# One decoder layer on one core: x in four column strips, the gate's 16 columns fetched with the first weight group, its second product in fp32r, and the last output tile in two halves

## What was changed

Five things change together.

- x is fetched in four strips of 256 columns (both row tiles at once). TensorE transposes a strip and goes on with products before it transposes the next; half 0 is taken tile by tile, its first k tile rounded by VectorE. The nine warm-up products are split 3, 4, 2 around the transpose of `g_mix` and of strip 0.
- The first group of `w_in` and the 16 gate columns, neighbours in memory, come with one row of 528 columns per k row; half 0 as two k tiles on two queues. They lie in one buffer across raw slots 0 to 3, so half 8 and later ones are loaded once half 3 has been split.
- `positions` is fetched as two rows, transposed by TensorE, and read from PSUM.
- The gate's columns are packed three times as (high, low), so its product comes out as 96 rows; `ga` high and low against `w_gla_a2` high and low, three terms stacked in 96 rows, is then one fp32r product of 256 columns per token tile. The transpose of the gains for later norms moves behind half 7, and the sums over the log gates from behind half 6 to behind half 7.
- At the end the last 256 columns of token tile 1 get a PSUM bank of their own and are computed after the other 256; the sigmoid, product, sum and store of a piece wait for that piece alone.

```diff
-WARM_UP = 9
+WARM_UP = (3, 4, 2)
+STRIP = 256
+STRIPS = D // STRIP
...
+GATE_BANKS = [4, 5, 6, 7, 0]
 
 T_BANK = [4, 4, 0]
+
+
+def strip_place(i, kt):
+    return (2, 0) if (i, kt) == (0, 1) else (T_BANK[i] + kt // 2, kt % 2)
...
-        ga_T = sb("ga_T", [2 * LOWRANK, SEQ])
-        a2 = sb("a2", [2 * LOWRANK, 256])
+        ga_T = sb("ga_T", [GA_ROWS, SEQ], F32R)
+        a2_raw = sb("a2_raw", [GA_ROWS, 256])
+        a2 = sb("a2", [GA_ROWS, 256], F32R)
...
+        raw_g0 = w_raw[:, 0:KT * G0_COLS].rearrange("p (k c) -> p k c", k=KT)
+        w_ga = raw_g0[:, :, 0:LOWRANK]
+        pos_i, pos_rows = angle[0:T, :].bitcast(I32), turns[0:T, :]
+        ga_copies = ga_pack[:, :, 0:GA_ROWS].rearrange("p k (r h l) -> p k r h l", r=3, h=2)
+        w_ga_3 = w_ga[:, :, :].unsqueeze(2).broadcast_to([P, KT, 3, LOWRANK])
...
             def load(v, src):
                 if v >= RAW:
-                    sp.wait_ge(lo_done, v - RAW + 1)
+                    sp.wait_ge(lo_done, max(v - RAW + 1, H_GROUP[1]))
                 nc.sync.dma_start(raw_slot(v, src.shape[1]), src).then_inc(raw_ready[v % RAW], 16)
 
-            def small_loads(j):
-
-                if j == 0:
-                    nc.sync.dma_start(w_ga[:, :, :], w_in[:, C_GA:C_GA + LOWRANK].rearrange("(k p) n -> p k n", p=P)).then_inc(ga_in, 16)
-                if j == 1:
-                    for t in range(T):
-                        nc.sync.dma_start(pos_i[:, t:t + 1], positions[t * P:(t + 1) * P].unsqueeze(1)).then_inc(pos_in, 16)
-                    nc.sync.dma_start(inv_b[:, :], inv_freq.partition_broadcast(P)).then_inc(inv_in, 16)
-                    for t in range(T):
-                        nc.sync.dma_start(p_sb[:, t, :], p[t * P:(t + 1) * P, :]).then_inc(p_in, 16)
-                if j == 2:
-                    nc.sync.dma_start(gain_rows[0:KT, :], g_ffn.rearrange("(k p) -> k p", p=P)).then_inc(rows_in, 16)
-                    nc.sync.dma_start(gain_rows[KT:2 * KT, :], g_gate.rearrange("(k p) -> k p", p=P)).then_inc(rows_in, 16)
-                    for r in range(2):
-                        nc.sync.dma_start(a2[r * LOWRANK:(r + 1) * LOWRANK, :], w_a2).then_inc(a2_in, 16)
-                    nc.sync.dma_start(b_a_b[:, :], b_a.partition_broadcast(P)).then_inc(b_in, 16)
-                if j == 3:
-                    nc.sync.dma_start(g_mq_b[:, :], g_mq.partition_broadcast(P)).then_inc(bc_in, 16)
-                    nc.sync.dma_start(g_mk_b[:, :], g_mk.partition_broadcast(P)).then_inc(bc_in, 16)
-                    nc.sync.dma_start(g_gla_b[:, :], g_gla.partition_broadcast(P)).then_inc(bc_in, 16)
-
+            def load_strip(b):
+                c = slice(b * STRIP, (b + 1) * STRIP)
+                nc.sync.dma_start(h[:, :, c], x[:, c].rearrange("(t p) n -> p t n", p=P)).then_inc(x_in[b], 16)
+
+            load_strip(0)
+            def first_group(k0, kn):
+                return w_in[k0 * P:(k0 + kn) * P, C_GA:C_GA + G0_COLS].rearrange("(k p) n -> p k n", p=P)
+
+            nc.sync.dma_start(raw_g0[:, 0:1, :], first_group(0, 1)).then_inc(first_raw, 16)
+            for b in range(1, STRIPS):
+                load_strip(b)
+                nc.sync.dma_start(raw_g0[:, 2 * b:2 * b + 2, :], first_group(2 * b, 2)).then_inc(raw_ready[b], 16)
+            nc.sync.dma_start(a2_raw[:, :], w_a2.unsqueeze(0).broadcast_to([6, LOWRANK, 256])).then_inc(a2_in, 16)
+            load(H_GROUP[1], cols_half(w_in, 0, GROUP_COLS[1]))
             for t in range(T):
-                nc.sync.dma_start(h[:, t, :], x[t * P:(t + 1) * P, :]).then_inc(x_in[t], 16)
-            for i, n0 in enumerate(GROUP_COLS):
+                nc.sync.dma_start(p_sb[:, t, :], p[t * P:(t + 1) * P, :]).then_inc(p_in, 16)
+            for j in range(1, 4):
+                load(H_GROUP[1] + j, cols_half(w_in, 2 * j, GROUP_COLS[1]))
...
+            for i in range(2, 6):
                 if i == 5:
                     nc.sync.dma_start(g_ple_b[:, :], g_ple.partition_broadcast(P)).then_inc(ple_in, 16)
                     for n in range(2):
                         load(H_PP + n, cols_half(w_pp, 0, n * NW))
                 for j in range(4):
...
+                if (i, b) == (0, 0):
+                    act.wait_ge(first_x_T, 1)
...
+            nc.scalar.dma_start(raw_g0[:, 1:2, :],
+                                w_in[P:2 * P, C_GA:C_GA + G0_COLS].rearrange("(k p) n -> p k n", p=P)).then_inc(raw_ready[0], 16)
+            nc.scalar.dma_start(pos_i[:, :], positions.rearrange("(t p) -> t p", p=P)).then_inc(pos_in, 16)
+            nc.scalar.dma_start(inv_b[:, :], inv_freq.partition_broadcast(P)).then_inc(inv_in, 16)
             nc.scalar.preload_act_table(ACT.Sin)
             act.wait_ge(gains_ready, 1)
             high_transposed(0, 0)
-            split(0)
+            act.wait_ge(raw_ready[0], 16)
+            nc.scalar.activation(w_hi[:, 0, NW:], raw_half(0)[:, 1, :], ACT.Copy).then_inc(hi_done, 1)
             high_transposed(0, 1)
             split(1)
...
+            split(4)
             act.wait_ge(consts, 1)
             nc.scalar.activation(triangles[:, 0, :], tri[:, :], ACT.Copy).then_inc(triangles_ready, 1)
             nc.scalar.activation(triangles[:, 1, :], rest[:, :], ACT.Copy).then_inc(triangles_ready, 1)
+            act.wait_ge(a2_in, 16)
+            nc.scalar.activation(a2[:, :], a2_raw[:, :], ACT.Copy).then_inc(a2_rounded, 1)
             act.wait_ge(ga_done, 1)
-            nc.scalar.activation(ga_T[:, :], ps[0:2 * LOWRANK, 4, 0:SEQ], ACT.Copy).then_inc(ga_copied, 1)
+            nc.scalar.activation(ga_T[:, :], ps[0:GA_ROWS, 4, 0:SEQ], ACT.Copy).then_inc(ga_rounded, 1)
             act.wait_ge(p_T, 1)
-            nc.scalar.activation(p_hi[:, :, :], ps[:, 2, :].rearrange("p (k s) -> p k s", k=2), ACT.Copy).then_inc(p_hi_ready, 1)
-            split(4)
+            nc.scalar.activation(p_hi[:, :, :], ps[:, 6, :].rearrange("p (k s) -> p k s", k=2), ACT.Copy).then_inc(p_hi_ready, 1)
+            split(5)
             act.wait_ge(trig_arg, 1)
             nc.scalar.activation(sin_t[:, :], angle[:, :], ACT.Sin).then_inc(trig_ready, 1)
             nc.scalar.activation(cos_t[:, :], turns[:, :], ACT.Sin).then_inc(trig_ready, 1)
             nc.scalar.preload_act_table_set("natural_log_exp_and_others")
             act.wait_ge(ms_ready, 1)
             rough_rsqrt(rs[:, 0:T], ms[:, 0:T], rough_ready)
-            split(5)
...
+            dve.wait_ge(first_raw, 16)
+            nc.vector.tensor_copy(w_hi[:, 0, 0:NW], raw_half(0)[:, 0, :]).then_inc(first_w_hi, 1)
+            dve.wait_ge(first_act_hi, 1)
+            first_low(0).then_inc(first_act_lo, 1)
+            dve.wait_ge(first_w_hi, 1)
+            nc.vector.tensor_tensor(w_lo[:, 0, 0:NW], raw_half(0)[:, 0, :], w_hi[:, 0, 0:NW].bitcast(F32),
+                                    ALU.subtract).then_inc(first_w_lo, 1)
+            dve.wait_ge(act_hi_ready, 1)
+            first_low(1).then_inc(act_lo_ready, 1)
+            dve.wait_ge(hi_done, 1)
+            nc.vector.tensor_tensor(w_lo[:, 0, NW:], raw_half(0)[:, 1, :], w_hi[:, 0, NW:].bitcast(F32),
+                                    ALU.subtract).then_inc(lo_done, 1)
+            dve.wait_ge(pos_in, 16)
+            nc.vector.tensor_copy(pos_rows[:, :], pos_i[:, :]).then_inc(pos_rows_ready, 1)
             low_transposed(0, 1)
...
+            dve.wait_ge(a2_rounded, 1)
+            lo_rows = slice(2 * LOWRANK, 4 * LOWRANK)
+            nc.vector.tensor_tensor(a2[lo_rows, :], a2_raw[lo_rows, :], a2[lo_rows, :].bitcast(F32), ALU.subtract).then_inc(a2_ready, 1)
             dve.wait_ge(ss_ready, T)
             mean_eps(ms[:, 0:T], ss[:, 0:T], D, ms_ready)
-            dve.wait_ge(gains_T, 2)
-            nc.vector.tensor_copy(gains[:, KT:3 * KT], ps[:, 3, KT:3 * KT]).then_inc(gains_ready, 1)
+            dve.wait_ge(ga_rounded, 1)
+            lo_rows = slice(4 * LOWRANK, GA_ROWS)
+            nc.vector.tensor_tensor(ga_T[lo_rows, :], ps[lo_rows, 4, 0:SEQ], ga_T[lo_rows, :].bitcast(F32), ALU.subtract).then_inc(ga_copied, 1)
+            split(4)
             dve.wait_ge(p_hi_ready, 1)
-            nc.vector.tensor_tensor(p_lo[:, :, :], ps[:, 2, :].rearrange("p (k s) -> p k s", k=2), p_hi[:, :, :].bitcast(F32),
+            nc.vector.tensor_tensor(p_lo[:, :, :], ps[:, 6, :].rearrange("p (k s) -> p k s", k=2), p_hi[:, :, :].bitcast(F32),
                                     ALU.subtract).then_inc(p_lo_ready, 1)
-            split(4)
+            split(5)
             dve.wait_ge(rough_ready, 1)
...
+            for i, (n, t, c0, c1) in enumerate(GATE_PIECES):
+                gt, columns = gate_tmp[:, n, t, c0:c1], slice(n * NW + c0, n * NW + c1)
+                dve.wait_ge(gate_done, i + 1)
+                link(nc.vector.tensor_tensor(gt, gt, e[:, t, columns], ALU.mult))
+                nc.vector.tensor_tensor(gt, gt, h[:, t, columns], ALU.add).then_inc(out_ready, 1)
...
+            def warm_up(n):
+                for _ in range(n):
```

(172 more changed lines are left out.)

46 lines of the change are left out of this document (28 added, 18 removed).

## The program it belongs to

```python
u = rms_norm(h, g_mix)                       # h = x, 256 x 1024
z = u @ w_in                                 # 1024 x 3088
gq, gk, gv, gg, ga, mq, mk, mv = split(z)    # ga: 16 columns
a_pre = ga @ w_gla_a2 + b_gla_a              # 16 -> 256
log_a = log_sigmoid(a_pre) / 16
o_gla = rms_norm(gla_chunked(gq, gk, gv, log_a), g_gla_out) * silu(gg)
q = rope(rms_norm(mq, g_moba_q), positions); k = rope(rms_norm(mk, g_moba_k), positions)
h = h + concat(o_gla, moba_attention(q, k, mv)) @ w_out
h = h + square(relu(rms_norm(h, g_ffn) @ w_up)) @ w_down
gate = sigmoid(rms_norm(h, g_ple_gate) @ w_ple_gate)
out = h + gate * rms_norm(p @ w_ple_proj, g_ple_emb)
```

## Where the time went without the edit

| | before |
|---|---|
| median of 3 runs | 333.47 us (333.3 to 333.83) |
| profiled execution, its own time | 333.71 us |
| its span in the profile | 332.0 us |
| TensorE busy | 324.1 us (98%) |
| VectorE busy | 222.2 us (67%) |
| ScalarE busy | 182.9 us (55%) |
| share of TensorE in the chain that ended last | 96% |

### Profiler output for the unedited kernel

How to read it: one execution, slowest core, us unless ns; L and a number is a source line. 1 busy time by engine, 2 the same in 40 slices (tenths; PEclk the granted TensorE clock), 3 DMA queues, 4 the chain that set the end, 5 groups by cost and what they waited for, 6 DMA issues and landing times.

```text
span 332.0 us, 4702 instructions
## 1 busy us (share of the span) xinstructions
PE 324.1 (98%) x1687; PEld 272.0 (82%) x1687; DVE 222.2 (67%) x318; ACT 182.9 (55%) x258; POOL 23.8 (7%) x33
## 2 busy tenths in 40 slices
PE   6999999999999999999999999999999999999994
PEld 3788888887888889988888888888888888888883
DVE  2788899576885488767547565575465655756853
ACT  3695965578555637645553555355535553645841
POOL 4033540000710000000000000000000000000000
PEclk9999999999999999999999999999999999999999
DMA  7798676743425363765655656657556566560012
GB/s 258 235 393 278 192 246 183 259 134 102 156 84 182 116 182 136 239 197 160 220 196 169 212 190 183 196 157 220 192 177 202 190 191 190 169 204 11 0 44 84
DMA packets 27326, 59.13 MB, mean 178 GB/s; under 512 B 3448, under 2 KB 4528, under 8 KB 27312
## 3 DMA queue, kind: packets, MB, share of 16 engines
q1 hardware_dynamic: 27296, 58.93, 55.2%
q10 hardware_dynamic: 16, 0.00, 0.0%
HBM read 57.88 MB, written 1.05 MB: 178 GB/s over the span
## 4 chain that ended last, share of the span: by engine, by line
PE 96%; DMA 2%; ACT 0%; DVE 0%; SPq 0%; issue 0%; DVEq 0%
PE ps L979 19%; PE ps L983 19%; PE ps L980 19%; PE ps L1247 16%; PE ps L1249 8%; PE ps L1226 4%; PE ps L1001 3%; DMA w_raw<-in_w_in 2%; PE ps L1007 1%; PE ps L1316 1%; PE ps L1315 1%; PE ps L1314 1%; PE ps L1160 1%; PE ps L1084 1%; PE ps L1109 1%; PE ps L1207 1%
## 5 line engine op out<-in xcount | busy, mean ns | idle before, releaser
L863 DVE TENSOR_TENSOR w_lo<-w_raw,w_hi 128x1024 fp32r<-128x1024 f32 x56 | 68.5, 1224 | 57.3 <-ACT w_hi L514 57.1
L514 ACT ACTIVATE w_hi<-w_raw 128x1024 fp32r<-128x1024 f32 x56 | 59.3, 1061 | 75.2 <-PE ps L1249 40.2
L560 DVE TENSOR_TENSOR w_lo<-w_raw,w_hi 128x1024 fp32r<-128x1024 f32 x50 | 62.7, 1264 | 27.6 <-ACT w_hi L305 27.4
L305 ACT ACTIVATE w_hi<-w_raw 128x1024 fp32r<-128x1024 f32 x50 | 52.6, 1058 | 36.1 <-PE ps L983 32.6
L1247 PE MATMUL ps<-act_hl,w_hi 128*128 128x512 f32 x224 | 70.3, 395 | 0.0
L979 PE MATMUL ps<-w_hi,mix_hi 128*128 128x512 f32 x160 | 62.5, 391 | 0.0
L980 PE MATMUL ps<-w_lo,mix_hi 128*128 128x512 f32 x160 | 62.3, 389 | 0.0
L1249 PEld LDWEIGHTS ps<-act_hl,w_lo 128*128 128x128 f32 x224 | 42.1, 188 | 9.9
L983 PE MATMUL ps<-w_hi,mix_lo 128*128 128x512 f32 x160 | 49.9, 389 | 0.0
L1249 PE MATMUL ps<-act_hl,w_lo 128*128 128x256 f32 x224 | 44.0, 278 | 0.0
L979 PE MATMUL ps<-w_hi,act_hl 128*128 128x512 f32 x108 | 43.7, 404 | 0.0
(11 more groups left out here) (223 smaller groups left out, 331.2 us busy)
## 6 DMA issues: line engine op xcount, KB each, us to landing
w_raw<-in_w_up SPq DMA_DIRECT2D x32, 512.0 KB, 4.3
w_raw<-in_w_down SPq DMA_DIRECT2D x32, 512.0 KB, 4.3
w_raw<-in_w_in SPq DMA_DIRECT2D x24, 512.0 KB, 5.5
w_raw<-in_w_out SPq DMA_DIRECT2D x8, 512.0 KB, 3.4
w_raw<-in_w_ple_gate SPq DMA_DIRECT2D x8, 512.0 KB, 4.3
h<-in_x SPq DMA_DIRECT2D x2, 512.0 KB, 3.7
w_raw<-in_w_ple_proj SPq DMA_DIRECT2D x2, 512.0 KB, 4.3
out<-z SPq DMA_DIRECT2D x3, 256.0 KB, 2.0
```

What stands on the lines that cost most here:

```text
L305: nc.scalar.activation(w_hi[:, v % PAIRS, :], w_raw[:, v % RAW, :], ACT.Copy).then_inc(hi_done, 1)
L514: nc.scalar.activation(w_hi[:, v % PAIRS, :], w_raw[:, v % RAW, :], ACT.Copy).then_inc(hi_done, 1)
L560: nc.vector.tensor_tensor(w_lo[:, v % PAIRS, :], w_raw[:, v % RAW, :], w_hi[:, v % PAIRS, :].bitcast(F32), ALU.subtract).then_inc(lo_done, 1)
L863: nc.vector.tensor_tensor(w_lo[:, v % PAIRS, :], w_raw[:, v % RAW, :], w_hi[:, v % PAIRS, :].bitcast(F32), ALU.subtract).then_inc(lo_done, 1)
```

## On the chip

The edit hardly moved the run time (+0.43%).

The changed kernel takes 335.09 us (median of 6 runs, 334.83 to 335.46) against 333.52 us before (6 runs): a ratio of 1.0043, with a 95% interval from 1.0033 to 1.0053. It is slower by 0.43%, some 1.4 us. The profiled execution took 334.83 us, with a span of 333.1 us, 1.1 longer than before.

A forecast was written before the change was run, and what follows sets the result against it. TensorE was taken to bound the kernel (busy 98% of the span, 96% of the chain); 333.47 less 1.1 (start), 0.8 (middle) and 0.7 (end) gave 330.9 us, with a range of 330.0 to 332.2.

The forecast's parts named there:

- the start: Up to the first products: first product near 6.2 us, 2.8 earlier; transposes and switches give back 1.45 and 0.25; net 1.1.
- the low-rank product: Middle, the gate's fp32 product from 23.01 to 24.06 us: as two fp32r products about 0.25 us; net gain 0.8.
- the end: After the last matmul: one sigmoid piece left instead of two, 0.8 us less; narrower matmuls give 0.1 back; net 0.7.
- the rest keeps its order and is only shifted: After half 4: order unchanged, only shifted; weights for halves 4 to 7 earlier, half 8's later but well before use.
- preparation that ends in time: Before the low-rank gate's second product: its longer preparation should end some 1 us before TensorE asks for it.
- the narrow matmuls: At the kernel's end: narrower matmuls give back 0.1 us of the 0.8 gained there.
- The rival that was named: Late loads or slow first products: half 3 about 1.5 us later, low-rank wait another 2; about 335.5 us; slower: 0.03.

## Afterwards

### Why the prediction was wrong

A "half" is here a block of 128 x 1024 weights, numbered in the order of use; VectorE's split writes its low part, and TensorE waits for it. A "stand" is a time in which TensorE waits.

- **What it said.** 330.9 us, 0.8% faster, with 93% for faster: 1.1 us from the start, 0.8 from the low-rank product, 0.7 from the end, and everything behind half 4 merely shifted. Measured: 335.09 us, ratio 1.0043. The direction was wrong.
- **The step that failed: "the rest keeps its order and is only shifted".** It did not keep its order. The change also moves the sums over the log gate (small products between two halves) from in front of half 7 to behind it. Before, those sums kept TensorE busy from 32.37 to 34.12 while VectorE finished half 7's low part at 33.14. Behind half 7 they cover nothing, and TensorE stands 1.0 us before half 7. The transpose of the gains for later norms moved with them: VectorE's copy of it then waited 1.80 us in front of all its later work, and TensorE stood another 0.6 us for the decayed keys. This moved order is the main cause of the outcome: with the sums and that transpose put back in front of half 7, the changed kernel took 333.36 us (ratio 0.9989) instead of 335.09 (1.0043); with only the sums moved in the old kernel, it took 334.83 us (1.0026), with the first stand and not the second. Splitting half 7 earlier, with the sums left behind it, took away the first stand and gave 334.16 us (1.0014).
- **The whole miss is 4.0 us**, from 2.6 faster to 1.4 slower. By the ratios, the moved order is 1.8 of it. The fp32r product is 1.4: it costs 0.6 with the sums in their old place, where 0.8 of gain was forecast. The other 0.8 is the start and the end, which together with all that stayed of the change gave 1.0 and not 1.8.
- **A shift needs every engine to shift.** The sum counted TensorE's gains and never asked how far VectorE was ahead. At half 6 it was 0.4 us ahead (low part ready 29.25, used 29.64). TensorE came 1.34 us earlier at half 4, VectorE's splits of halves 6 and 7 only 0.36, so half of the gain was gone at half 6 (0.69 left). At the decayed keys VectorE had been a mere 0.1 us ahead (ready 57.68, used 57.78). "Busy 98%, 96% of the chain" says that TensorE is the limit now, not by how much. Under "Optimization Strategies" the Trainium skill's "Perfetto Trace Analysis" says to work on the engines that block the critical path when the matmul engine idles for them; by that rule, the trace agrees: the stands before halves 4, 6 and 7 all end on VectorE's splits.
- **The low-rank product: right on TensorE, wrong in the whole.** It took 0.77 us from its first matmul to the next half, 0.38 of that a wait, instead of 1.05; forecast was 0.25. But its two subtractions cost VectorE 0.41 and 0.42 us in just that queue, which the forecast took as "preparation that ends in time". It ended 0.54 us before TensorE asked for the product (forecast about 1), and the splits of the halves behind it came too late. With the plain fp32 product put back, and nothing else, the kernel took 333.93 us (1.0002); with the sums put back as well 332.79 (0.9970), against 333.36 with the stacked product. So the fp32r product makes this kernel 0.6 us slower with the sums in their old place, and with them in the new one 1.2 by the medians, 1.4 by the ratios and 0.9 by the profiled executions.
- **The start: right in kind, a little too large.** First transposes at 5.06 us (forecast 5.0), first product at 6.29 (6.2), half 3 at 19.12, 0.95 earlier than before (1.1). In the profiled executions of the four other kernels with this start, half 3 came at 19.29 to 19.52, 0.55 to 0.78 earlier, with waits of 0.38 to 0.70 us for the third strip of x against 0.20. With the strips and the two-piece end kept, and the fp32 product and the old place of the sums back, the kernel is 0.3% faster than before, so these two together are a gain; no run took them apart.
- **The end: right in kind, small error in size.** 0.86 us less behind the last matmul (forecast 0.8), but the narrow matmuls gave back about 0.3 and not 0.1: a matmul of 256 columns follows at 0.12 us, half of a 512-column one would be 0.113, and 48 of them make 0.3.
- **The gains' transpose.** Put into the sums, it makes that stretch 2.11 us instead of 1.75 and saves about 0.2 where it was. The forecast had it as nothing, and its copy in VectorE's queue as well.
- **The rival that was named** (late strips and slow first products, half 3 later by 1.5 us, and a wait of 2 for the low-rank product) did not happen: half 3 came earlier, the third strip cost a wait of 0.20 us, and the product waited for nothing. That its time of 335.5 us lay close to the measured one is luck. Nor do its terms give that time: 333.47 + 1.5 + 2 less the end's 0.7 is 336.3, and only with the product's own 0.8 taken off as well 335.5. The risk that came true, the preparation on VectorE, was in it only as a wait of the product itself.

### What to carry to other kernels

Before adding up what the busiest engine saves, read at the next few points where it takes something from another engine how early that was ready: the smallest of these leads caps the gain unless the feeder moves too. Small jobs that the limiting engine does between two big ones may be what hides the feeder's time; moving one is a change of its own, to be costed like the rest. A small result that is made later holds up everything behind its use in the reader's queue, so look there too. And an operation made cheaper on the full engine is paid for if its preparation goes into the queue of the engine that is next to full.

### What the runs showed of the hardware

In these traces VectorE and GpSimd slow each other. VectorE's refinement of the row scales, four steps on 128 x 2 values, takes 0.16 us a step late in the kernel before (first fence), and 0.27 to 0.39 where GpSimd runs the rope tables, their rows alternating (second fence); a GpSimd product of 0.46 us took 1.48 beside VectorE's split (22.05 to 23.27).

```profile
311.67 0.16 DVE L566 TENSOR_TENSOR nt<-nt,ms 128x2 f32<-128x2 f32 x1
311.87 0.17 DVE L567 TENSOR_SCALAR nt<-nt 128x2 f32<-128x2 f32 x1
```

```profile
22.10 1.48 POOL L941 TENSOR_TENSOR rope_q<-cos_t,g_mq_b 128x128 f32<-128x128 f32 x1 [17.51 <-ACT cos_t L365]
...
23.95 0.46 POOL L941 TENSOR_TENSOR rope_q<-cos_t,g_mq_b 128x128 f32<-128x128 f32 x1
24.04 0.38 DVE L566 TENSOR_TENSOR nt<-nt,ms 128x2 f32<-128x2 f32 x1
...
24.46 0.39 DVE L567 TENSOR_SCALAR nt<-nt 128x2 f32<-128x2 f32 x1
```

This sits in the very stretch of VectorE's queue that leads to half 6, and an estimate from these rows puts it at some 0.8 us there (four steps of 0.27 to 0.39 against four of 0.16); no run here took it away. The Trainium skill, "SBUF — State Buffer", section "SBUF: two separate sides", says that GpSimd and VectorE's operations with two SBUF inputs share one port pair, held by one of them for a whole instruction; the alternating rows with two inputs agree. The third step reads only one tensor and is slow as well, 0.39 us, and these rows don't say whether by its own mode or by the instructions around it.

A stand also costs a little more than itself: the first product behind one is followed after 0.33 us and not 0.23 (33.17 behind 32.84 in the kernel after). It is not the stand alone: in the kernel before the first product of half 4, right behind the plain fp32 product and without a wait, is followed after 0.34 us too (24.40 behind 24.06).
